# All low halves of the weights, and the key products of the decay levels, on VectorE

## The chip, the cores and the metric

One Trainium2 chip; the kernel runs on 8 of its cores, each with its own rows of the batch and no traffic between them. A core has five engines that run their own instruction queues in order: TensorE (PE; PEld are its weight loads), VectorE (DVE), ScalarE (ACT), GpSimd (POOL) and SyncE (SP), and 16 DMA engines. The metric is the device time of the slowest core, in us.

## The reference

One layer of a decoder step, for a prompt of 256 positions and 8 sequences of 4 new positions, all in float32:

```
u  = rms_norm(x) @ w_in            # 2048 -> q f i g (HGRN2, 8 heads of 128), q k v (16 / 4 heads of 64)
oa = hgrn2_scan(silu(q), log_f, (1-lb)*sigmoid(-f), i)   # decaying state per head
ob = sliding window attention, 128 back, relative bias, sinks, softmax
x  = x + concat([rms_norm(oa)*silu(g), ob]) @ w_out      # 2048 -> 2048
x  = x + (silu(h @ w_gate) * (h @ w_up)) @ w_down        # h = rms_norm(x), 2048 -> 5632 -> 2048
```

It returns both outputs, the new keys and values, and the states.

## The kernel before, in words

Each core holds 40 rows of its own (32 of the prompt, 8 of the samples; `OWN`), and, for the keys and states before them, more rows of the prompt. All weights pass through every core: 192 slabs of 128 x 2048 values, 1 MB each, in the order f, kv, qb, qa, g, i (slabs 0 to 43), `w_out` (44 to 59), gate and up in eight slabs a block of 512 columns (60 to 147), down (148 to 191).

TensorE multiplies in a rounded type, so each slab is split in two. ScalarE copies `raw` into `wh` (the rounded high half, `high(i)`, L559); then `wl = raw - wh` is the low half (`low(i)`), made by VectorE (L831) for 154 slabs and by GpSimd (L385) for the 38 slabs in `ON_POOL`: 16, 21, 24, 27, 30, 49, 53, 57, and every fourth from 65 to 181. TensorE multiplies the high half as soon as it is there (L1153, L1165, L1176, L1188) and then the low half (L1157, L1168, L1179, L1191), and raises `used`.

The buffers set the coupling: six of `raw`, three of `wh`, two of `wl`. SyncE's load of slab i waits for the low half of slab i - 6; `high(i)` waits until TensorE has used slab i - 3, `low(i)` until it has used slab i - 2. The low halves of each engine count on a semaphore of their own; `low_ready(i)` names the engine's semaphore and count.

The order of the work is written out by hand. Each engine runs a loop over the slabs; at step i it first does what `at(i)` (on TensorE `before(i)`) lists, then the slab. On VectorE `at(i)` has, at 16 to 24, the norms of keys and queries (L854, L860, L869, L872); at 29 and 31 the shift and division of the softmax; at 27, 31, 35, 39 and twice a feed-forward block the sum of a block's two parts (`block_sum`, L849, which waits for ScalarE's copy at L574); at 50 to 54 the scaling of the head outputs (L1048) and the split of the result (L1052), for which TensorE waits before slab 52; at 56 to 63 the sum with the residual (L1110, L1111); in the feed-forward the gate and the product with it (L1090, L1097).

The ten decay levels (two halves of the heads, five levels) run at steps 34 to 43. For each, TensorE sums (L1237), ScalarE takes the exponential (L708), VectorE multiplies the queries with it (L996) and GpSimd the keys (`level_keys`, L394); TensorE waits for both, transposes them (L1326) and multiplies (L1335). GpSimd's own list also has the bias (L498), its DMAs, and at 55 two products for the states of the samples (L526). Each entry of that list is reached only when the low halves ahead of it are done.

Of the kernel before, what the change touches and what calls it, by code (L numbers as in the profile page):

```python
# [75 lines left out]
PIECES = SLAB // BLK  # L76
RAW, WH, WL = 6, 3, 2


ON_POOL = sorted({16, 21, 24, 27, 30} | set(range(S_O + 5, S_FFN, 4)) | set(range(S_FFN + 5, N_SLABS - 8, 4)))  # L80

X2_ADD = [S_OC + n for n in (4, 6, 8, 10)]
X2_TURN = [S_OC + n for n in (5, 7, 9, 11)]
# [92 lines left out]
def layer_kernel(nc, x_a, x_b, x_own, cache_k, cache_v, state_in, gains_d, heads_d, lower_d, sinks_d, table_d, weights,  # L176
# [4 lines left out]
    with ExitStack() as ctx:  # L181
# [110 lines left out]
        raw_in = [ctx.enter_context(nc.semaphore(f"raw_in{i}")) for i in range(RAW)]  # L292
        first_in = [ctx.enter_context(nc.semaphore(f"first_in{k}")) for k in range(PIECES)]
        high_done = ctx.enter_context(nc.semaphore("high_done"))
        low_done = [ctx.enter_context(nc.semaphore(f"low_done_{e}")) for e in ("dve", "pool")]

        def low_ready(i):

            pool = i in ON_POOL
            return low_done[pool], sum((j in ON_POOL) == pool for j in range(i + 1))  # L300
        x_in = [s[f"x_in{i}"] for i in range(8)]

        def linker(eng, sem):
# [17 lines left out]
        @block.sync  # L321
        def _(sp):
            def load_x(i):
                q, t = divmod(i, 2)
                sp.dma_start(x_raw[t][q], (x_a, x_b)[t][:, 512 * q:512 * q + 512]).then_inc(x_in[i], 16)

            def load(i):

                if i >= RAW:
                    sp.wait_ge(*low_ready(i - RAW))  # L330
                sp.dma_start(raw[:, i % RAW, :], weights[i]).then_inc(raw_in[i % RAW], 16)

            def load_first(k):
                cols = slice(BLK * k, BLK * k + BLK)
                sp.dma_start(raw[:, 0, cols], weights[0][:, cols]).then_inc(first_in[k], 16)  # L335

            sp.dma_start(gains[:, :, :], gains_d).then_inc(s["gains_in"], 16)
            load_x(0)
            load_first(0)
            load_x(1)  # L340
            for k in range(1, PIECES):
                load_first(k)
            for i in range(1, 3):
                load_x(2 * i)
                load_x(2 * i + 1)
                load(i)
            load_x(6)
            load_x(7)
            sp.dma_start(const[:, :], c_all).then_inc(s["const_in"], 16)
            for i in range(3, N_SLABS):  # L350
                load(i)
                if i == 16:
                    sp.wait_ge(s["bias_set"], 2)
                    sp.dma_start(c_k, cache_k.rearrange("b s c -> s b c")).then_inc(s["cache_in"], 16)
                    sp.dma_start(c_v, cache_v.rearrange("b s c -> s b c")).then_inc(s["cache_in"], 16)
                k = i - 17
                if 0 <= k < KVH:

                    sp.wait_ge(s["line_out"], 32)
                    for at0, n, shift in ((0, OWN_P, 0), (OWN, A_PREV, A_PREV), (P, B_KEYS, WIN)):  # L360
                        src = bass.AP(bias_rows.tensor, G * k * OWN_P * LINE + LINE_TOP - shift,
                                      [[OWN_P * LINE, G], [LINE - 1, OWN_P], [1, n]])
                        sp.dma_start(bias[:, k, at0:at0 + n], src).then_inc(s["bias_in"], 16)

                    for b in range(SB):
                        for at0, n, shift in ((WIN * b, WIN, WIN), (SB * WIN + LS * b, LS, 0)):
                            src = bass.AP(bias_rows.tensor, G * k * OWN_P * LINE + LINE_TOP - shift,
                                          [[OWN_P * LINE, G], [LINE - 1, LS], [1, n]])
                            row = 32 * k + 16 * b
                            sp.dma_start(s_bias[row:row + 16, at0:at0 + n], src).then_inc(s["bias_in"], 16)  # L370

            for n in range(4):
                sp.wait_ge(s["y_done"], n + 1)
                sp.dma_start(y_out[:, BLK * n:BLK * n + BLK], x2[0:OWN, BLK * n:BLK * n + BLK]).then_inc(s["y_sent"], 16)
            sp.wait_ge(s["y_sent"], 16 * 4)

        @block.gpsimd
        def _(pool):
            link = linker(pool, s["seq_pool"])
            mul = nc.gpsimd.tensor_tensor  # L380

            def low(i):
                pool.wait_ge(high_done, i + PIECES)
                pool.wait_ge(s["used"], i - WL + 1)
                mul(wl[:, i % WL, :], raw[:, i % RAW, :], wh[:, i % WH, :].bitcast(F32), ALU.subtract).then_inc(low_done[1], 1)  # L385
                pool.wait_ge(*low_ready(i))

            def level_keys(u):

                half, lv = divmod(u, len(LEVELS))  # L390
                pool.wait_ge(s["e_exp"], u + 1)
                if u >= 2:
                    pool.wait_ge(s["lv_turned"], u - 1)
                mul(k_lv[0:OWN, u % 2, :], ka[0][0:OWN, BLK * half:BLK * half + BLK], w_lv[0:OWN, u % 2, :], ALU.mult)\  # L394
                    .then_inc(s["kw_done"], 1)
                pool.wait_ge(s["kw_done"], u + 1)

            nc.gpsimd.memset(ones[:, :], 1.0).then_inc(s["ones_set"], 1)
            nc.gpsimd.memset(table[:, :], NEG).then_inc(s["table_set"], 1)
# [63 lines left out]
            def at(i):  # L463
# [37 lines left out]
                if i == 32:  # L501
                    pool.wait_ge(s["pv_done"], 1)
                    nc.gpsimd.memset(qt_s, 0.0).then_inc(s["qts_zero"], 1)
                    pool.wait_ge(s["qts_zero"], 1)
                if 0 <= i - 34 < UNITS:
                    level_keys(i - 34)
                if i == 46:

                    pool.wait_ge(s["lv_turned"], UNITS)
# [27 lines left out]

            for i in range(S_QB, N_SLABS):
                at(i)
                if i in ON_POOL:  # L540
                    low(i)
            pool.wait_ge(s["st_out"], 16 * (1 + SB))
            pool.wait_ge(s["pool_outs"], 16 * 3)

# [278 lines left out]
        def _(dve):  # L823
# [3 lines left out]
            def low(i):  # L827
                dve.wait_ge(high_done, i + PIECES)
                if i >= WL:
                    dve.wait_ge(s["used"], i - WL + 1)  # L830
                tt(wl[:, i % WL, :], raw[:, i % RAW, :], wh[:, i % WH, :].bitcast(F32), ALU.subtract).then_inc(low_done[0], 1)  # L831

            def x_gains(i):
                q, t = divmod(i, 2)
# [71 lines left out]
            def at(i):  # L906
# [81 lines left out]
                if 0 <= i - 34 < UNITS:  # L988
# [4 lines left out]
                    dve.wait_ge(s["qa_done"], half + 1)  # L993
                    if u >= 2:
                        dve.wait_ge(s["lv_turned"], u - 1)
                    tt(q_lv[0:OWN, u % 2, :], qa[0:OWN, BLK * half:BLK * half + BLK], w_lv[0:OWN, u % 2, :], ALU.mult)\  # L996
                        .then_inc(s["qw_done"], 1)
                if 0 <= i - 38 < UNITS:

                    u = i - 38  # L1000
# [117 lines left out]
            for i in range(N_SLABS):  # L1118
                at(i)
                if i == S_FFN + 8:  # L1120
                    dve.wait_ge(s["rt2_done"], 1)
                    nc.vector.reciprocal(rs2[0:OWN], rs2[0:OWN]).then_inc(s["rstd2"], 1)
                    dve.wait_ge(s["rstd2"], 1)
                if i not in ON_POOL:
                    low(i)
                if i in Y_ADD:
                    y_block(Y_ADD.index(i))
            y_block(2)
# [3 lines left out]
        def _(pe):  # L1132
# [8 lines left out]
            def tiles_slab(i, q, out, rows):  # L1141
# [4 lines left out]
                for k in range(4):  # L1146
                    if i == 0:
                        pe.wait_ge(high_done, k + 1)
                    for t in range(2):
                        if i == 0 and k == 0:  # L1150
                            pe.wait_ge(s["xl_done"], t + 1)
                        for x in (xh, xl):
                            mm(out[t], x[t][:, 4 * q + k, rows[t]], hi[:, k, :], start=(q == 0 and k == 0 and x is xh), stop=False)  # L1153
                pe.wait_ge(*low_ready(i))
                for k in range(4):
                    for t in range(2):
                        ins = mm(out[t], xh[t][:, 4 * q + k, rows[t]], lo[:, k, :], start=False, stop=(q == 3 and k == 3))  # L1157
# [2 lines left out]
            def own_slab(i, q, b, slot=range(KD)):  # L1160
# [2 lines left out]
                pe.wait_ge(high_done, i + PIECES)  # L1163
                for k in range(4):
                    mm(bank[b][0:STAT, :], own_s[:, slot[4 * q + k], :], hi[:, k, :], start=(q == 0 and k == 0), stop=False)  # L1165
                pe.wait_ge(*low_ready(i))
                for k in range(4):
                    ins = mm(bank[b][0:STAT, :], own_s[:, slot[4 * q + k], :], lo[:, k, :], start=False, stop=(q == 3 and k == 3))  # L1168
                ins.then_inc(s["used"], 1)
# [1 line left out]
            def row_slab(i, stat, first):  # L1171
# [2 lines left out]
                pe.wait_ge(high_done, i + PIECES)  # L1174
                for n in range(4):
                    mm(bank[n][0:STAT, :], stat, hi[:, n, :], start=first, stop=False)  # L1176
                pe.wait_ge(*low_ready(i))
                for n in range(4):
                    ins = mm(bank[n][0:STAT, :], stat, lo[:, n, :], start=False, stop=False)  # L1179
                ins.then_inc(s["used"], 1)  # L1180
# [1 line left out]
            def column_slab(i, j, stat):  # L1182
# [3 lines left out]
                pe.wait_ge(high_done, i + PIECES)  # L1186
                for k in range(4):
                    mm(bank[n][0:STAT, :], stat[:, 4 * half + k, :], hi[:, k, :], start=False, stop=False)  # L1188
                pe.wait_ge(*low_ready(i))
                for k in range(4):  # L1190
                    ins = mm(bank[n][0:STAT, :], stat[:, 4 * half + k, :], lo[:, k, :], start=False, stop=(half == 1 and k == 3))  # L1191
                ins.then_inc(s["used"], 1)
# [413 lines left out]
```

## Time and profile before

| | us |
|---|---|
| median of 2 runs (744.18 to 745.71) | 744.94 |
| the profiled execution | 742.99 |
| its span on the slowest core, core 4 | 741.2 |
| spans of the 8 cores | 732.1 to 741.2 |

All rows below are of core 4. Times in them are us from the span's start, unless a column says ns. "x38" counts instructions, "wl<-raw,wh" names what is written and read, "40x512" is partitions by elements, and "<-ACT wh L559 63.2" names who ended an idle time. The DMA share is the mean busy share of the 16 DMA engines; PEclk is the granted share of TensorE's clock, 1.00 for 2.4 GHz and 0.50 for 1.2 GHz.

### The profile page before, as it was taken

How to read it: one execution, taken by the hardware profiler on the slowest of the kernel's cores; microseconds unless marked ns; L12 is line 12 of the kernel's file. 1: busy time of each engine (PE TensorE's matmuls, PEld its weight loads, DVE VectorE, ACT ScalarE, POOL GpSimd, SP SyncE). 2: the span in 40 equal slices, each digit the busy share in tenths (PEclk: the TensorE clock that was granted, in tenths of full speed). 3: DMA queues.
4: the chain of work that ended last, by engine and by line, in shares of the span. 5: the costliest groups of instructions: out<-in, count | busy, mean ns of one | idle time of the engine just before them, and what ended most of it. 6: DMA issues, size and time to landing. Idle time of an engine off the chain costs nothing.

```text
span 741.2 us, 6648 instructions; the slowest of 8 cores (732.1 to 741.2 us)
## 1 busy us (share of the span) xinstructions
PE 580.8 (78%) x2415; PEld 391.7 (53%) x2415; DVE 590.3 (80%) x382; ACT 466.5 (63%) x397; POOL 292.3 (39%) x113
## 2 busy tenths in 40 slices
PE   2789967798999998587778786868686878786875
PEld 1568644455777774354456454545454545453553
DVE  2988888976666865898898987788888887666687
ACT  2357576857466356566766666766676666666664
POOL 3795755372222112902434443242424242434310
PEclk9999989977899999989898998898998798999889
DMA  8995558976454477889899999999999999999993
GB/s 198 326 310 190 187 169 267 317 254 244 165 171 151 167 220 276 284 280 325 299 324 332 320 355 324 341 348 341 348 327 344 342 348 344 327 346 346 343 339 128
DMA packets 33576, 210.60 MB, mean 284 GB/s; under 512 B 5613, under 2 KB 6301, under 8 KB 9048
## 3 DMA queue, kind: packets, MB, share of 16 engines
q1 hardware_dynamic: 32168, 205.49, 82.3%
q0 software_dynamic: 1376, 4.69, 2.2%
q8 instruction: 19, 0.31, 0.2%
q14 instruction: 13, 0.11, 0.0%
HBM read 208.17 MB, written 2.90 MB: 285 GB/s over the span
## 4 chain that ended last, share of the span: by engine, by line
PE 29%; DMA 25%; DVE 22%; issue 9%; ACT 7%; POOL 5%; SPq 1%; DVEq 0%; POOLq 0%; ACTq 0%
DMA raw<-in_weights 24%; DVE wl L831 14%; PE bank L1153 7%; ACT wh L559 5%; POOL wl L385 5%; PE bank L1168 5%; PE bank L1157 4%; PE bank L1165 3%; DMA reg_h<-in_x_a 2%; DVE reg_h L933 1%; PE bank L1179 1%; PE bank L1217 1%; PE bank L1191 1%; SPq L335 1%; PE bank L1326 1%
## 5 line engine op out<-in xcount | busy, mean ns | idle before, releaser
L831 DVE TENSOR_TENSOR wl<-raw,wh 128x2048 fp32r<-128x2048 f32 x154 | 397.1, 2600 | 82.1 <-ACT wh L559 63.2
L559 ACT ACTIVATE wh<-raw 128x2048 fp32r<-128x2048 f32 x191 | 363.4, 1911 | 132.5 <-DMA raw<-in_weights 103.6
L385 POOL TENSOR_TENSOR wl<-raw,wh 128x2048 fp32r<-128x2048 f32 x38 | 175.9, 4628 | 301.3 <-ACT wh L559 233.3
L1168 PE MATMUL bank<-wl,own_s 128*104 128x512 f32 x448 | 144.8, 450 | 79.5 <-POOL wl L385 58.2
L1168 PEld LDWEIGHTS bank<-wl,own_s 128*104 128x104 f32 x448 | 81.0, 192 | 133.1 <-POOL wl L385 68.6
L1165 PE MATMUL bank<-wh,own_s 128*104 128x512 f32 x448 | 141.5, 443 | 1.0 <-ACT wh L559 1.0
L1165 PEld LDWEIGHTS bank<-wh,own_s 128*104 128x104 f32 x448 | 84.4, 192 | 35.5 <-issue 1.9
L1153 PE MATMUL bank<-wh,reg_x 128*128 128x512 f32 (+1 forms) x320 | 82.4, 412 | 17.9 <-ACT wh L552 13.4
L1153 PEld LDWEIGHTS bank<-wh,reg_x 128*128 128x128 f32 (+1 forms) x320 | 59.7, 190 | 35.5 <-ACT wh L552 13.4
L1179 PE MATMUL bank<-wl,reg_x 128*104 128x512 f32 x144 | 47.9, 462 | 24.9 <-POOL wl L385 23.1
L1157 PE MATMUL bank<-wl,reg_x 128*128 128x512 f32 (+1 forms) x160 | 41.8, 405 | 10.5 <-DVE wl L831 10.5
L1179 PEld LDWEIGHTS bank<-wl,reg_x 128*104 128x104 f32 x144 | 27.1, 198 | 41.1 <-POOL wl L385 26.7
L1176 PE MATMUL bank<-wh,reg_x 128*104 128x512 f32 x144 | 45.4, 443 | 3.3 <-DVE ga L849 3.3
L1097 DVE SCALAR_TENSOR_TENSOR ga<-ga,rs,qb 40x512 f32<-40x512 f32 x11 | 40.5, 3686 | 0.4
L1157 PEld LDWEIGHTS bank<-wl,reg_x 128*128 128x128 f32 (+1 forms) x160 | 29.3, 185 | 20.1 <-DVE wl L831 12.3
L1176 PEld LDWEIGHTS bank<-wh,reg_x 128*104 128x104 f32 x144 | 28.2, 197 | 15.1 <-DVE ga L849 3.7
L394 POOL TENSOR_TENSOR reg_s<-reg_h,qb 40x512 f32<-40x512 f32 x10 | 18.3, 1832 | 35.7 <-PE bank L1326 24.2
L574 ACT ACTIVATE parts<-bank 40x512 f32<-40x512 f32 x28 | 16.5, 589 | 16.5 <-PE bank L1168 16.2
L849 DVE TENSOR_TENSOR ga<-bank,parts 40x512 f32<-40x512 f32 x13 | 8.9, 681 | 15.9 <-ACT parts L574 10.5
L714 ACT ACTIVATE lv_t<-bank 128x320 f32<-128x320 f32 x10 | 4.3, 433 | 24.4 <-PE bank L1326 24.4
L1191 PE MATMUL bank<-wl,own_s 128*104 128x512 f32 x32 | 10.1, 440 | 9.6 <-DVE wl L831 8.5
L996 DVE TENSOR_TENSOR reg_h<-qa,qb 40x512 f32<-40x512 f32 x10 | 8.3, 828 | 8.7 <-PE bank L1326 7.3
(281 smaller groups left out, 557.0 us busy)
## 6 DMA issues: line engine op xcount, KB each, us to landing
raw<-in_weights SPq DMA_DIRECT2D x191, 1024.0 KB, 12.0
reg_h<-in_x_a SPq DMA_DIRECT2D x4, 256.0 KB, 10.8
raw<-in_weights SPq DMA_DIRECT2D x4, 256.0 KB, 10.8
reg_h<-in_x_b SPq DMA_DIRECT2D x4, 256.0 KB, 11.9
reg_s<-in_state_in POOLq DMA_DIRECT2D x2, 512.0 KB, 8.2
sample_state<-reg_s POOLq DMA_DIRECT2D x2, 512.0 KB, 10.4
const<-in_c_all SPq DMA_DIRECT2D x1, 769.0 KB, 16.8
reg_l<-in_lower POOLq DMA_DIRECT2D x1, 512.0 KB, 11.2
```

The costliest lines, as they stand in the source:

```text
L385: mul(wl[:, i % WL, :], raw[:, i % RAW, :], wh[:, i % WH, :].bitcast(F32), ALU.subtract).then_inc(low_done[1], 1)
L394: mul(k_lv[0:OWN, u % 2, :], ka[0][0:OWN, BLK * half:BLK * half + BLK], w_lv[0:OWN, u % 2, :], ALU.mult)\
L559: nc.scalar.activation(wh[:, i % WH, :], raw[:, i % RAW, :], ACT.Copy).then_inc(high_done, 1)
L831: tt(wl[:, i % WL, :], raw[:, i % RAW, :], wh[:, i % WH, :].bitcast(F32), ALU.subtract).then_inc(low_done[0], 1)
L1097: nc.vector.scalar_tensor_tensor(out=zu[0:OWN, c % 2, :], in0=zu[0:OWN, c % 2, :], scalar=rs2[0:OWN], in1=gs[0:OWN, c % 2, :], op0=ALU.mul ...
L1153: mm(out[t], x[t][:, 4 * q + k, rows[t]], hi[:, k, :], start=(q == 0 and k == 0 and x is xh), stop=False)
L1157: ins = mm(out[t], xh[t][:, 4 * q + k, rows[t]], lo[:, k, :], start=False, stop=(q == 3 and k == 3))
L1165: mm(bank[b][0:STAT, :], own_s[:, slot[4 * q + k], :], hi[:, k, :], start=(q == 0 and k == 0), stop=False)
L1168: ins = mm(bank[b][0:STAT, :], own_s[:, slot[4 * q + k], :], lo[:, k, :], start=False, stop=(q == 3 and k == 3))
L1176: mm(bank[n][0:STAT, :], stat, hi[:, n, :], start=first, stop=False)
L1179: ins = mm(bank[n][0:STAT, :], stat, lo[:, n, :], start=False, stop=False)
L1191: ins = mm(bank[n][0:STAT, :], stat[:, 4 * half + k, :], lo[:, k, :], start=False, stop=(half == 1 and k == 3))
```

## The change

All 192 low halves are made by VectorE, in its loop behind `at(i)`; GpSimd makes none, and `ON_POOL`, `low_ready` and the second semaphore go. The key product of a decay level follows the query product on VectorE. GpSimd keeps the rest of its list, and is no longer held in step by the slabs.

```diff
-ON_POOL = sorted({16, 21, 24, 27, 30} | set(range(S_O + 5, S_FFN, 4)) | set(range(S_FFN + 5, N_SLABS - 8, 4)))
...
-        low_done = [ctx.enter_context(nc.semaphore(f"low_done_{e}")) for e in ("dve", "pool")]
+        low_done = ctx.enter_context(nc.semaphore("low_done"))
...
                 if i >= RAW:
-                    sp.wait_ge(*low_ready(i - RAW))
+                    sp.wait_ge(low_done, i - RAW + 1)
...
-            def low(i):
-                pool.wait_ge(high_done, i + PIECES)
-                pool.wait_ge(s["used"], i - WL + 1)
-                mul(wl[:, i % WL, :], raw[:, i % RAW, :], wh[:, i % WH, :].bitcast(F32), ALU.subtract).then_inc(low_done[1], 1)
-                pool.wait_ge(*low_ready(i))
-
-            def level_keys(u):
...
-                if 0 <= i - 34 < UNITS:
-                    level_keys(i - 34)
...
-                if i in ON_POOL:
-                    low(i)
...
-                    tt(q_lv[0:OWN, u % 2, :], qa[0:OWN, BLK * half:BLK * half + BLK], w_lv[0:OWN, u % 2, :], ALU.mult)\
-                        .then_inc(s["qw_done"], 1)
+                    cols = slice(BLK * half, BLK * half + BLK)
+                    tt(q_lv[0:OWN, u % 2, :], qa[0:OWN, cols], w_lv[0:OWN, u % 2, :], ALU.mult).then_inc(s["qw_done"], 1)
+                    tt(k_lv[0:OWN, u % 2, :], ka[0][0:OWN, cols], w_lv[0:OWN, u % 2, :], ALU.mult).then_inc(s["kw_done"], 1)
...
-                if i not in ON_POOL:
-                    low(i)
+                low(i)
...
-                pe.wait_ge(*low_ready(i))
+                pe.wait_ge(low_done, i + 1)
```

## Rows read from the trace of the kernel before

**Rows 1.** The page's first part: busy us of each engine, share of the span, instructions.

```profile
PE 580.8 (78%) x2415; PEld 391.7 (53%) x2415; DVE 590.3 (80%) x382; ACT 466.5 (63%) x397; POOL 292.3 (39%) x113
```

**Rows 2.** Busy time in two stretches: PE, PEld, DVE, ACT, POOL; PEclk, DMA, GB/s.

```profile
180.00:265.00 85.00, 83.46 (x490) 64.91 (x491) 60.65 (x57) 45.35 (x54) 18.53 (x11) 0.91 0.50 167
...
450.00:722.00 272.00, 206.20 (x740) 133.91 (x739) 215.19 (x102) 181.89 (x116) 95.60 (x21) 0.89 1.00 341
```

**Rows 3.** Waits, 427 to 742 us: who for whom, us, times, longest.

```profile
ACT wh L559 <- DMA raw<-in_weights: 97.9, 93, 2.0
...
PE bank L1168 <- POOL wl L385: 37.5, 14, 3.5
...
PE bank L1179 <- POOL wl L385: 23.1, 8, 3.2
```

**Rows 4.** Timeline of ScalarE: start us, us, instruction, idle before it.

```profile
450.62 1.92 ACT L559 ACTIVATE wh<-raw 128x2048 fp32r<-128x2048 f32 x1 [1.06 <-DMA raw<-in_weights]
...
721.88 1.91 ACT L559 ACTIVATE wh<-raw 128x2048 fp32r<-128x2048 f32 x1 [0.41 <-DMA raw<-in_weights]
```

**Rows 5.** Groups of instructions by line and shape: busy us, mean ns, idle before.

```profile
L831 DVE TENSOR_TENSOR wl<-raw,wh 128x2048 fp32r<-128x2048 f32 x154 | 397.1, 2600 | 82.1 <-ACT wh L559 63.2 <-PE bank L1157 6.9 <-PE bank L1168 4.7
...
L385 POOL TENSOR_TENSOR wl<-raw,wh 128x2048 fp32r<-128x2048 f32 x38 | 175.9, 4628 | 301.3 <-ACT wh L559 233.3 <-PE bank L1168 60.1 <-PE bank L1179 7.9
...
L1097 DVE SCALAR_TENSOR_TENSOR ga<-ga,rs,qb 40x512 f32<-40x512 f32 x11 | 40.5, 3686 | 0.4
...
L394 POOL TENSOR_TENSOR reg_s<-reg_h,qb 40x512 f32<-40x512 f32 x10 | 18.3, 1832 | 35.7 <-PE bank L1326 24.2 <-ACT qb L708 11.2
...
L1090 DVE SCALAR_TENSOR_TENSOR qb<-qa,rs,parts 40x512 f32<-40x512 f32 x11 | 8.1, 736 | 0.0
```

**Rows 6.** Timeline of VectorE in five stretches.

```profile
144.77 0.68 DVE L869 TENSOR_TENSOR qb<-qb,qrs 40x512 f32<-40x512 f32 x1
...
177.83 2.28 DVE L831 TENSOR_TENSOR wl<-raw,wh 128x2048 fp32r<-128x2048 f32 x1
...
292.19 4.48 DVE L831 TENSOR_TENSOR wl<-raw,wh 128x2048 fp32r<-128x2048 f32 x2
...
296.60 0.48 DVE L1052 TENSOR_TENSOR own_s<-bank,own_s 128x320 fp32r<-128x320 f32 x1
...
310.11 5.89 DVE L831 TENSOR_TENSOR wl<-raw,wh 128x2048 fp32r<-128x2048 f32 x1
```

**Rows 7.** Timeline of GpSimd in two stretches.

```profile
145.47 4.54 POOL L385 TENSOR_TENSOR wl<-raw,wh 128x2048 fp32r<-128x2048 f32 x1 [9.33 <-ACT wh L559]
...
171.94 4.56 POOL L385 TENSOR_TENSOR wl<-raw,wh 128x2048 fp32r<-128x2048 f32 x1 [9.71 <-PE bank L1168]
...
301.21 7.72 POOL L526 TENSOR_TENSOR reg_h<-reg_h,const 8x1024 f32<-8x1024 f32 x2
...
309.00 4.85 POOL L385 TENSOR_TENSOR wl<-raw,wh 128x2048 fp32r<-128x2048 f32 x1
```

**Rows 8.** Groups of VectorE by line and shape, 107 to 180 us.

```profile
L831 DVE TENSOR_TENSOR wl<-raw,wh 128x2048 fp32r<-128x2048 f32 x12 | 30.6, 2561 | 7.2 <-ACT wh L559 3.8 <-PE bank L1168 3.4
...
L872 DVE TENSOR_TENSOR qa<-qb,heads 40x256 f32<-40x256 f32 x4 | 5.9, 1511 | 0.1
...
L869 DVE TENSOR_TENSOR qb<-qb,qrs 40x512 f32<-40x512 f32 x2 | 5.8, 2876 | 0.1
```

**Rows 9.** Busy time in four stretches, columns as in rows 2.

```profile
120.00:144.00 24.00, 15.28 (x59) 9.80 (x57) 23.65 (x19) 16.09 (x17) 9.90 (x4) 0.86 1.00 334
...
312.00:320.00 8.00, 3.94 (x11) 2.50 (x12) 6.57 (x5) 1.67 (x3) 1.85 (x1) 0.62 0.30 99
...
356.00:372.00 16.00, 11.30 (x38) 7.61 (x39) 13.80 (x7) 11.50 (x9) 7.73 (x2) 0.79 0.85 288
...
372.00:427.00 55.00, 45.63 (x197) 30.57 (x196) 51.51 (x42) 36.08 (x25) 21.57 (x6) 0.93 1.00 327
```

**Rows 10.** Line L849, until when VectorE sat idle before it: us, times.

```profile
  ACT parts L574: 17.6, 18
```

More of the change, by code:

```diff
@@ L294, in layer_kernel @@
         high_done = ctx.enter_context(nc.semaphore("high_done"))
-        low_done = [ctx.enter_context(nc.semaphore(f"low_done_{e}")) for e in ("dve", "pool")]
-        def low_ready(i):
-            pool = i in ON_POOL
-            return low_done[pool], sum((j in ON_POOL) == pool for j in range(i + 1))
+        low_done = ctx.enter_context(nc.semaphore("low_done"))
         x_in = [s[f"x_in{i}"] for i in range(8)]
@@ L380, in _ @@
             mul = nc.gpsimd.tensor_tensor
-            def low(i):
-                pool.wait_ge(high_done, i + PIECES)
-                pool.wait_ge(s["used"], i - WL + 1)
-                mul(wl[:, i % WL, :], raw[:, i % RAW, :], wh[:, i % WH, :].bitcast(F32), ALU.subtract).then_inc(low_done[1], 1)
-                pool.wait_ge(*low_ready(i))
-            def level_keys(u):
[L390 to L396, printed above, removed]
             nc.gpsimd.memset(ones[:, :], 1.0).then_inc(s["ones_set"], 1)
@@ L830, in low @@
                     dve.wait_ge(s["used"], i - WL + 1)
-                tt(wl[:, i % WL, :], raw[:, i % RAW, :], wh[:, i % WH, :].bitcast(F32), ALU.subtract).then_inc(low_done[0], 1)
+                tt(wl[:, i % WL, :], raw[:, i % RAW, :], wh[:, i % WH, :].bitcast(F32), ALU.subtract).then_inc(low_done, 1)
             def x_gains(i):
@@ L1165, in own_slab @@
                     mm(bank[b][0:STAT, :], own_s[:, slot[4 * q + k], :], hi[:, k, :], start=(q == 0 and k == 0), stop=False)
-                pe.wait_ge(*low_ready(i))
+                pe.wait_ge(low_done, i + 1)
                 for k in range(4):
@@ L1176, in row_slab @@
                     mm(bank[n][0:STAT, :], stat, hi[:, n, :], start=first, stop=False)
-                pe.wait_ge(*low_ready(i))
+                pe.wait_ge(low_done, i + 1)
                 for n in range(4):
@@ L1188, in column_slab @@
                     mm(bank[n][0:STAT, :], stat[:, 4 * half + k, :], hi[:, k, :], start=False, stop=False)
-                pe.wait_ge(*low_ready(i))
+                pe.wait_ge(low_done, i + 1)
                 for k in range(4):
```

## The prediction

> **What bounds the kernel now.** I read the engine totals first, then the kernel cut into stages, then the transfers inside the stages, then the two groups of subtractions. The totals name nobody: VectorE is busy 590.3 of 741.2 us, TensorE 580.8, GpSimd 292.3 [rows 1]. The stages differ. From 180 to 265 us TensorE computes for 83.46 of 85.00 us while the transfers are half idle [rows 2]: this stage ends when TensorE ends. From 450 to 722 us the 16 DMA engines are busy all the time at 341 GB/s [rows 2], and in the last 315 us ScalarE waited 93 times, 97.9 us in all, for a weight slab to land [rows 3]. There the pace is the transfers': the pass of ScalarE over slab 100 starts at 450.62 and that over slab 188 at 721.88, so 271.26 us for 88 slabs, 3.08 us a slab [rows 4]. A slab is 1 MB, and its load waits until the low half of six slabs earlier is done.
>
> Between these stand two stretches in which nobody is full: 107 to 180 us (slabs 16 to 32, five low halves on GpSimd) and 300 to 427 us (slabs 55 to 92, eight on GpSimd). What can be won lies there alone. Behind 427 us an earlier start is kept and nothing is added.
>
> **What a low half costs on either engine.** On GpSimd it takes 4628 ns in the mean (x38), on VectorE 2600 ns (x154) [rows 5]. The mean on VectorE mixes two kinds. Alone it takes 2.28 us, as at 177.83 [rows 6], and queued back to back 2.20 us each, as the two at 292.19 show with 4.48 us for both [rows 6]. Beside GpSimd it waits: the one that begins at 310.11 ends at 316.00, while GpSimd's low half runs from 309.00 to 313.85 [rows 6, 7]; it got its 2.15 us only after GpSimd had finished. So the two do not run side by side; one of them holds the other off. The same shows in other work: `zu` times `gs` (L1097) is 3686 ns where the like instruction at L1090 is 736 ns, on the same shape [rows 5], because it always falls beside GpSimd's slab; and of the two at L869, 5.8 us together [rows 8], one is 0.68 us, at 144.77 [rows 6], so the other was 5.1.
>
> So a slab on GpSimd takes some 4.5 us away from the pair, and on VectorE 2.2 us. The sum for VectorE's busy time is: plus 38 x 2.28 = 86.6 for the low halves; plus 10 x 0.68 = 6.8 for the key products (0.68 is what L869 takes alone on the same 40x512); minus 397.1 - 154 x 2.28 = 46.0 of blocked time at L831; minus 11 x (3.69 - 0.74) = 32.4 at L1097; minus some 17 for other held-off work, of which L869's 4.4 and L872's 4.3 (5.9 for four, less 4 x 0.41) are the largest pieces [rows 8]. That is 590.3 - 2.0: VectorE ends with about 588 us busy and 38 more slabs done. GpSimd drops to 292.3 - 175.9 - 18.3 = 98 [rows 1, 5].
>
> **Part 1, the low halves of slabs 16, 21, 24, 27, 30 (107 to 180 us).** I walked the slabs in VectorE's new order with the durations above and the waits of the code. Slab 19 ends at about 127.3, because the product in front of it (L860) is held off for less. Slab 24 is ready to start when its high half is made, at 141.5, and VectorE is free at 142.5: done at 144.8, where GpSimd ended at 145.47 + 4.54 = 150.01 [rows 7]. Slab 27 comes to 152.0. Slab 30 has to wait until TensorE is through with slab 28, which follows the attention scores and decays, and ends at 167.3 instead of 171.94 + 4.56 = 176.50 [rows 7]. Then come ScalarE's exponentials and the division of the softmax, and slab 31 ends at 172.5, against 177.83 + 2.28 = 180.11 [rows 6]. Gain 7.6 us; 10.5 if TensorE is granted its full 2.4 GHz here, where the share was 0.86 from 120 to 144 [rows 9]. From the other side, VectorE's queue alone gives 5 x 2.2 = 11.0 added and 4.4 + 4.3 + 3.2 = 11.9 of held-off time removed (the 3.2 from twelve at L831 with 30.6 us, less 12 x 2.28) [rows 8], so 0.9. I take 8, nearer to the walk, because the walk has the waits of TensorE and ScalarE in it; range 1 to 11. The slabs are there: from 120 to 144 us the DMA engines are full [rows 9], and by the walk each slab lands 2 to 6 us ahead of its use.
>
> **Part 2, the ten key products (180 to 265 us).** They go from GpSimd, where they took 1832 ns each [rows 5], behind VectorE's query product, 0.68 each. TensorE waits for both before it transposes, so the pair is ready after 1.4 instead of 1.8 us. Nothing comes of it: TensorE is busy 98% of this stage [rows 2]. The one counter that VectorE now raises alone delays nobody: SyncE's loads and TensorE took the slabs in order before, too. Cost and gain 0; VectorE has 24 us free here (60.65 of 85.00 busy) to hide 6.8. If that cover went, the price would be those 6.8 us. Part 1's 8 us pass through this stage unchanged.
>
> **Part 3, slabs 49, 53, 57 (265 to 316 us).** GpSimd is no longer held in step by its low halves, so its two products for the sample states (L526, 7.72 us for the two, two low halves of 2.15 in between, so 1.7 each [rows 7]) start when the statistics are ready, at 287, and no longer at 301. The second then holds off the scaling of the head outputs (L1048), right before the pair at 292.19, by about 1.5 us. And slab 53 is now ahead of the instruction at 296.60 (L1052) [rows 6] for which TensorE waits before slab 52: 2.2 us more. So TensorE begins slab 52 some 3.7 us later. It is given back at once: slab 56, which now ends at 316.00 behind L526 and slab 57, ends at 310.9. What counts is the load it releases, number 62.
>
> **Part 4, slabs 65 to 181 (316 us on).** In the feed-forward stage VectorE needs for eight slabs 8 x 2.2 + 2 x 0.68 + 2 x 0.74 + 0.32, with gaps 21 us, or 2.6 a slab, under the transfers' 3.08. So the transfers are never idle again once they are full. How long they were idle before is read off: 312 to 320 us 0.70 x 8 = 5.6; 356 to 372 us 0.15 x 16 = 2.4; 372 to 427 us nothing [rows 9]; and about 1 more in 300 to 312 and 320 to 356. That is 9.0 us. Off it goes 1.4 for part 3, whose later slab 51 delays load 57 by so much. Net gain 7.6; range 2 (if the slower rows of full share, 327 GB/s [rows 9], mean that these loads are slow for another reason) to 12 (if they reach 341). TensorE's waits for GpSimd's slabs behind 427 us, 37.5 us at L1168 and 23.1 at L1179 [rows 3], look like more, but there the next slab has not landed anyway.
>
> **The sum.** The profiled execution took 742.99 us, span 741.2 and 1.8 around it. 742.99 - 8 - 0 - 7.6 = 727.4. The median of the two runs shown is 744.94, 1.95 above the profiled one; the same distance gives 729.3. Forecast 729 us, 2.1% faster. A difference under 2% (730.0 us here) cannot be told from no change, so the forecast lies on that edge.
>
> **Rivals.** (a) The transfers take most of it back: part 1 is not passed on, because VectorE's order (a low half behind the softmax's waits at slabs 29 and 31) costs what the shorter slab gives, or part 4 gives 2 only. With 1 + 2 it is 742, with nothing 745. For it speak the full DMA engines at 120 to 144 and from 372 on; against it the idle 312 to 320, which ends exactly when GpSimd's slab 57 lets slab 56 go. Chance 0.26.
>
> (b) More than forecast: 11 and 12 in place of 8 and 7.6, 722 us, or 718 if the idle time before 300 us shrinks too. It needs TensorE at 2.4 GHz through 107 to 180 and 341 GB/s from 300 on. Chance 0.12.
>
> (c) Slower: VectorE becomes the bound, because the time that it loses at L831 and L1097 is its own and not GpSimd's doing. Then from 450 on it needs 215.19 / 88 = 2.45 a slab now [rows 2], plus a quarter of 2.28, 3.02, plus its waits for ScalarE's parts (17.6 us in 18 waits, 26 sums [rows 10], so 0.68 twice in eight slabs, 0.17), 3.19 against 3.08. That is 0.1 x 132 slabs = 14 us, and 5 x 2.2 = 11 in the first stretch: 745 + 25 = 770 us. It decides from the point where VectorE needs more than 3.08 us a slab. Against it stands the 2.15 us behind GpSimd's end. Chance 0.07. The Trainium skill (Perfetto Trace Analysis, Optimizing Scalar/DVE Operations) has both sides of this: a saturated VectorE may be relieved by handing work to GpSimd, but as the two share an SBUF read port it might not help. By its first half, with the 684 us that plain addition gives VectorE, the time would be this rival's; by its second, with which the 2.15 us of this trace agree, the forecast's.
>
> **Chances.** The forecast's own case, 722 to 736, has 0.55. The range for 8 in 10 reaches from (b) to nearly all of (a): 716 to 743. Below 730.0 lie 0.33 of that case and all of (b): 0.45. Within 2% lie the other 0.22 and (a): 0.48. Slower: 0.07.
>
> **What would show it.** L831 with x192 and a mean near 2.3 us; L1097 near 0.74; VectorE busy 575 to 600 and GpSimd near 98; slab 31's low half ending near 172; from 180 to 265 the same length, 8 us earlier; no DMA gap like that at 312; ScalarE waiting for slabs from about 300 on, 110 to 130 times; 3.08 us a slab to the end. Wrong would be the forecast if VectorE's low halves stayed at 2.6, if a new wait of TensorE for L831 appeared at slabs 16 to 31, or if the DMA engines were full at less than 341 GB/s from 300 on.

## The result, and the profile after

The changed kernel takes 737.91 us (median of 11 runs), the kernel before on the same chip 745.65 (10 runs). In some executions of either kernel one die shows a lower granted clock and a longer time (0.79 against 0.94 in one of 752.03 us); these medians hold all executions, while every ratio and every mean span below leaves those out. The ratio is 0.9885, 95% interval 0.9862 to 0.9907: 8.6 us or 1.15% faster, which is within 2%. The forecast was 729 in 716 to 743. The profiled execution took 734.44 us, its slowest core 732.7, against 742.99 and 741.2.

The rows below are of that core, core 0; its line numbers have moved (L831 is now L804, L996 is L970 and the key product behind it L971, L1097 is L1071, L1048 is L1022, L1052 is L1026, L526 is L501, L385 and L394 are gone). First the engine totals, in answer to [rows 1], then the groups by line and shape, in answer to [rows 5].

```profile
PE 572.9 (78%) x2415; PEld 371.2 (51%) x2415; DVE 588.9 (80%) x430; ACT 467.2 (64%) x397; POOL 92.7 (13%) x65
```

```profile
L804 DVE TENSOR_TENSOR wl<-raw,wh 128x2048 fp32r<-128x2048 f32 x192 | 446.6, 2336 | 97.4 <-ACT wh L532 69.2 <-PE bank L1141 8.5 <-PE bank L1130 6.9
...
L1071 DVE SCALAR_TENSOR_TENSOR ga<-ga,rs,qb 40x512 f32<-40x512 f32 x11 | 8.2, 745 | 0.4
...
L971 DVE TENSOR_TENSOR reg_s<-reg_h,qb 40x512 f32<-40x512 f32 x10 | 6.8, 676 | 0.0
```

VectorE makes 38 more low halves in 1.4 us less of its own time, at 2336 ns each, where it was 2600. Now the stretches of [rows 2] and [rows 9], the second shifted with its stage, with the same columns.

```profile
120.00:144.00 24.00, 16.51 (x66) 11.14 (x65) 23.59 (x23) 18.01 (x18) 7.27 (x5) 0.86 0.97 319
172.00:257.00 85.00, 80.07 (x465) 61.10 (x464) 60.61 (x67) 49.06 (x56) 0.20 (x1) 0.92 0.49 178
300.00:312.00 12.00, 10.66 (x38) 7.25 (x36) 8.96 (x6) 8.69 (x8) 0.00 (x0) 0.82 0.72 260
312.00:320.00 8.00, 6.57 (x32) 4.16 (x31) 7.97 (x8) 5.37 (x7) 0.00 (x0) 1.00 0.99 303
320.00:356.00 36.00, 27.78 (x106) 16.45 (x105) 33.54 (x30) 28.82 (x26) 0.00 (x0) 0.95 1.00 337
356.00:372.00 16.00, 14.94 (x66) 10.40 (x65) 15.84 (x17) 11.60 (x10) 0.82 (x1) 0.89 0.98 341
372.00:427.00 55.00, 44.33 (x180) 27.85 (x178) 49.99 (x46) 36.77 (x26) 1.90 (x3) 0.94 1.00 334
450.00:722.00 272.00, 193.59 (x734) 112.28 (x733) 220.66 (x124) 182.71 (x116) 0.00 (x0) 0.99 0.99 339
```

The gap of the DMA engines at 312 to 320 is closed (0.30 to 0.99), that at 356 to 372 too. But 300 to 312 now stands at 0.72, a new gap of 3.4 us; the kernel before had 0.94 there, as the same view of it shows:

```profile
300.00:312.00 12.00, 6.43 (x25) 3.79 (x24) 11.97 (x5) 7.80 (x8) 11.84 (x4) 1.00 0.94 321
...
320.00:356.00 36.00, 27.98 (x110) 17.38 (x108) 30.83 (x28) 27.39 (x28) 5.96 (x2) 0.94 0.99 334
```

Behind 450 us the rate is what it was (339 against 341 GB/s), TensorE's clock rose from 0.89 to 0.99 and its busy time fell by 12.6 us, and none of that shortens the stage. The pace of ScalarE, as in [rows 4], from slab 100 to slab 188:

```profile
442.58 1.92 ACT L532 ACTIVATE wh<-raw 128x2048 fp32r<-128x2048 f32 x1 [2.02 <-DMA raw<-in_weights]
...
714.44 1.91 ACT L532 ACTIVATE wh<-raw 128x2048 fp32r<-128x2048 f32 x1 [1.02 <-DMA raw<-in_weights]
```

That is 271.86 us for 88 slabs, 3.09 a slab. The waits behind 427 us, in answer to [rows 3], have the transfers' as before and VectorE's in the place of GpSimd's:

```profile
ACT wh L532 <- DMA raw<-in_weights: 94.0, 89, 2.4
...
PE bank L1141 <- DVE wl L804: 45.3, 49, 1.5
...
PE bank L1152 <- DVE wl L804: 25.7, 30, 1.2
```

These rows are one core's. A better measure of where the time went is the distance between the ends of low halves, read from the timelines of all eight cores. Means of the eight, in us; "start" is what stands before slab 12's end, and the last column is late_products, the best version of the experiments, on another chip:

```
low halves     before   after   after - before   forecast   late_products
12 to 31         80.9    75.6        -5.3           -8          73.6
31 to 48         99.5    99.1        -0.4            0          99.1
48 to 56         36.9    34.6        -2.3         ) -7.6        28.5
56 to 92        111.4   108.1        -3.3         )            111.0
92 to 184       285.3   285.7        +0.4            0         287.3
184 to the end   26.5    27.0        +0.5            0          26.5
```

That is 10.4 us less; the start took 1.2 more in this execution (it lies ahead of everything that the change touches), so the mean span fell by 9.3 us, from 737.3 to 728.0.

### The profile page after: what moved, and what is told of

It is laid out like the page before. It is cut to its first block, busy times and chain, and to the rows that moved or that the text cites. A ratio compares the mean times of both kernels' runs of the same rounds, so it can differ in the third digit from the quotient of the medians.

```text
span 732.7 us, 6635 instructions; the slowest of 8 cores (722.1 to 732.7 us)
## 1 busy us (share of the span) xinstructions
PE 572.9 (78%) x2415; PEld 371.2 (51%) x2415; DVE 588.9 (80%) x430; ACT 467.2 (64%) x397; POOL 92.7 (13%) x65
## 4 chain that ended last, share of the span: by engine, by line
DMA 34%; PE 26%; DVE 23%; ACT 9%; issue 6%; SPq 1%; DVEq 0%; ACTq 0%
DMA raw<-in_weights 33%; DVE wl L804 17%; PE bank L1126 8%; ACT wh L532 7%; PE bank L1130 4%; PE bank L1141 3%; PE bank L1138 1%; DVE reg_h L906 1%; DMA reg_h<-in_x_b 1%; PE bank L1164 1%; SPq L328 1%; PE bank L1190 1%; PE bank L1152 1%; PE bank L1149 1%; PE bank L1299 1%
## 5 line engine op out<-in xcount | busy, mean ns | idle before, releaser
L804 DVE TENSOR_TENSOR wl<-raw,wh 128x2048 fp32r<-128x2048 f32 x192 | 446.6, 2336 | 97.4 <-ACT wh L532 69.2
L1141 PE MATMUL bank<-wl,own_s 128*104 128x512 f32 x448 | 136.1, 427 | 74.5 <-DVE wl L804 73.3
L1141 PEld LDWEIGHTS bank<-wl,own_s 128*104 128x104 f32 x448 | 73.0, 178 | 134.3 <-DVE wl L804 114.1
L1138 PE MATMUL bank<-wh,own_s 128*104 128x512 f32 x448 | 134.9, 426 | 4.4 <-ACT wh L532 3.8
L1138 PEld LDWEIGHTS bank<-wh,own_s 128*104 128x104 f32 x448 | 77.4, 180 | 40.8 <-ACT wh L532 9.3
L1152 PE MATMUL bank<-wl,reg_x 128*104 128x512 f32 x144 | 42.7, 419 | 25.8 <-DVE wl L804 25.7
L1149 PE MATMUL bank<-wh,reg_x 128*104 128x512 f32 x144 | 40.7, 405 | 6.1 <-DVE ga L822 5.4
L1152 PEld LDWEIGHTS bank<-wl,reg_x 128*104 128x104 f32 x144 | 22.2, 171 | 45.6 <-DVE wl L804 40.2
L1149 PEld LDWEIGHTS bank<-wh,reg_x 128*104 128x104 f32 x144 | 23.7, 172 | 17.6 <-DVE ga L822 5.8
L970 DVE TENSOR_TENSOR reg_h<-qa,qb 40x512 f32<-40x512 f32 x10 | 6.8, 681 | 10.6 <-PE bank L1299 9.3
L1164 PE MATMUL bank<-wl,reg_x 128*104 128x512 f32 x32 | 9.4, 415 | 7.6 <-DVE wl L804 7.5
L1161 PE MATMUL bank<-wh,own_s 128*104 128x512 f32 x32 | 10.7, 462 | 2.9 <-DVE own_s L1026 2.9
L809 DVE TENSOR_TENSOR reg_s<-reg_h,gains 128x512 f32<-128x512 f32 x4 | 4.5, 1116 | 9.7 <-DMA reg_h<-in_x_a 9.7
L1164 PE MATMUL bank<-wl,own_s 128*104 128x512 f32 x32 | 10.0, 439 | 2.8 <-DVE wl L804 2.8
## 6 DMA issues: line engine op xcount, KB each, us to landing
reg_h<-in_x_a SPq DMA_DIRECT2D x4, 256.0 KB, 10.4
```

## Experiments

The theory to be tried: part 1 and part 3 fell short because GpSimd, no longer held in step by its slabs, runs its other work and copies into the wrong places. First rival: the walk (part 1's reckoning from slab to slab) was too fast, because TensorE runs at half its clock there. Second rival: the transfers take the rest back, whatever happens ahead of 316 us.

Each kernel was timed beside the kernel before on its chip. Beside the ratio (slowest core) the table has the mean span of the eight cores, averaged over the executions, less the same of the kernel before; the standard error of that difference is 0.3 to 0.7 us (0.9 for late_copies, 1.0 for half_after, 1.1 for moved_copies). It resolves more than the slowest core, whose span moves by several us with each execution's start.

```
kernel           ratio [95%]               mean span - before
early_only       0.9970 [0.9945, 0.9995]     -5.2
mid_only         0.9970 [0.9939, 1.0000]     -3.1
late_only        0.9968 [0.9947, 0.9988]     -2.7
repeat           0.9895 [0.9847, 0.9942]     -8.9
late_copies      0.9883 [0.9850, 0.9916]    -10.1
paced_mid        0.9874 [0.9831, 0.9916]    -11.4
paced            0.9804 [0.9773, 0.9836]    -13.9
moved_copies     0.9813 [0.9785, 0.9841]    -13.9
reordered        0.9817 [0.9771, 0.9864]    -13.4
late_products    0.9781 [0.9755, 0.9807]    -15.8
half_before      0.9656 [0.9622, 0.9690]    -25.3
half_after       0.9077 [0.9054, 0.9100]    -72.6
```

**One part alone.** Three kernels take slabs out of `ON_POOL` of the kernel before, and `repeat` is the changed kernel again.

```diff
 early_only: -ON_POOL = sorted({16, 21, 24, 27, 30} | set(range(S_O + 5, S_FFN, 4)) | set(range(S_FFN + 5, N_SLABS - 8, 4)))
             +ON_POOL = sorted(set(range(S_O + 5, S_FFN, 4)) | set(range(S_FFN + 5, N_SLABS - 8, 4)))
 mid_only:   +ON_POOL = sorted({16, 21, 24, 27, 30} | set(range(S_FFN + 5, N_SLABS - 8, 4)))
 late_only:  +ON_POOL = sorted({16, 21, 24, 27, 30} | set(range(S_O + 5, S_FFN, 4)))
```

> Only the low halves of slabs 16, 21, 24, 27 and 30 go to VectorE; the other 33 and the key products stay on GpSimd. Theory A (part 1 as the prediction had it: a shorter slab where GpSimd was waited for): 8 us off, 737.6 against 745.6, slab 31's low half ends near 172.5. Theory B (in the changed kernel slabs 32 to 48 came only 3 us earlier, so that is all that part 1 is worth): 742.5, slab 31 ends near 176.5. Theory C (what part 1 gains is lost again behind slab 50, where the transfers are the pace): 745.6, no change.

> Only the low halves of slabs 49, 53 and 57 go to VectorE; the other 35 and the key products stay on GpSimd. Theory A (as the prediction had parts 3 and 4: slab 57 on GpSimd keeps slab 56 and with it load 62 back, and this is the gap of the DMA engines at 312 to 320; the 5.6 us of it are won, 1.4 of them lost again): 4 us off the mean span, the gap gone. Theory B (the gain of the late slabs needs all three parts; a transfer that starts earlier here only waits later for a low half on GpSimd): 0 to 1 us off, with the idle time of the DMA engines moved to 325 to 372 us.

> Only the 30 low halves from slab 65 on go to VectorE; slabs 16 to 57 and the key products stay as before. Theory A (the prediction's rows: the gap of the DMA engines at 312 to 320 hangs on slab 57, which stays with GpSimd; only 356 to 372 and crumbs are won): 2.4 + 1 = 3.4 us off, 742.2. Theory B (the late slabs carry all of part 4): 7 to 8 us off, 738. Theory C (behind 427 us transfers are the pace, and 316 to 427 too): no change, 745.6.

> The changed kernel itself, unedited, on the chip of the three beside it, so that they can be set against it. Both theories: 0.985 to 0.991 of the time before, 7 to 11 us off; mean span of the eight cores 10 to 13 us off.

The parts are 5.2, 3.1 and 2.7 us of mean span, 11.0 together, and the whole change 8.9 (the 2.1 between them are about twice their error). So no part carries it all, the sizes are two thirds to three quarters of the forecast's (5.2 of 8, 5.8 of 7.6), and early_only lies between theories A and B by its mean span; its ratio is nearer to no change. late_only is theory A by size, but not by what was written for it: from slab 62 to slab 73 its cores gain as much as the changed kernel's (31.0 us, 30.6 there, 37.5 before, medians of the cores), and from 73 to 92 they lose 5.7 of the 6.5 again (61.8 against 56.1). The loads did not come earlier: counted from slab 12's low half, slab 73 lands after 259.1 us there and after 258.2 in the kernel before, means of the cores. The low halves only came closer behind their loads, and behind slab 73 the transfers are the pace. mid_only closes most of the gap at 312 to 320 (0.90), opens one at 300 to 312 (0.79), and with 3.1 us is nearer to theory A's 4 than to B's 1.

```profile
300.00:312.00 12.00, 8.74 (x23) 5.60 (x23) 7.90 (x6) 5.43 (x4) 0.00 (x0) 0.57 0.79 282
312.00:320.00 8.00, 6.66 (x31) 4.40 (x30) 7.97 (x6) 6.87 (x7) 0.00 (x0) 1.00 0.90 266
```

**Holding GpSimd in step.** Four kernels edit the changed one:

```diff
 paced, in GpSimd's loop behind at(i) (paced_mid: only 49, 53, 57):
+                if i in (16, 21, 24, 27, 30, 49, 53, 57):
+                    pool.wait_ge(low_done, i + 1)
 late_copies, in GpSimd's step 25, ahead of the copies (L476, L477):
+                    pool.wait_ge(low_done, 27)
 moved_copies: paced, and the copies leave step 25 for a step of their own:
+                if i == 33:
+                    pool.wait_ge(low_done, 35)
```

> The changed kernel, but GpSimd waits at the eight places where its low halves stood up to slab 57 until VectorE has made that low half, so that its other work and copies come as late as before. Theory A (part 1 fell short because GpSimd, no longer held in step, sends its copies of the caches and its products into the stretch before slab 31): 4 to 5 us off the changed kernel, 733 to 734; the copies at 145 to 155 instead of 126, loads 24 to 28 land 12 us after issue instead of 18, slab 31 ends near 172. Theory B (the walk of part 1 was too fast because TensorE is granted half its clock from 144 us on): 737 to 738 as the changed kernel, slab 31 near 176.

> The changed kernel, but the two copies of the caches alone wait for the low half of slab 26; GpSimd's products come early as they do there. Theory A1 (the copies among the loads of slabs 24 to 28 are the cause): as far as the paced kernel, 733 to 734. Theory A2 (GpSimd's products beside VectorE's slab 19 are the cause): 737 to 738, and slab 19 ends near 130 still. Theory B (TensorE's clock): 737 to 738.

> The changed kernel, GpSimd held in step at slabs 49, 53 and 57 alone. Theory A (what the pacing of all eight gave, lies in part 3: the two products of the sample states no longer fall beside the scaling of the head outputs and the pair of low halves behind it): 2 to 3 us off the changed kernel, slab 48 to slab 56 takes 32.3 us as in the paced kernel instead of 34.8. Theory B (it lies before slab 31, from the products and copies there): as the changed kernel, 34.8.

> The paced kernel, and the two copies of the caches go out only behind the low half of slab 34, where the DMA engines are half idle. Theory A (the copies among the loads of slabs 23 to 28 still cost something when they are paced): slab 12 to slab 31 takes 72 to 73 us as against 73.9 there, every core under 75, and the mean span is 15 us off the kernel before instead of 14. Theory B (paced copies cost nothing; slab 24 to 31 is TensorE's at its granted clock): 73.9 and 14 as there.

The pacing gives 5 us of mean span beyond the changed kernel, with not one instruction less: theory A of `paced`. That refutes the second rival, as time won ahead of 316 us reaches the end. And the first rival does not explain these 5 us: the granted clock from 144 to 172 us is 0.70 in `paced` as in the changed kernel. Three pieces can be told apart, in the stages as in the rows.

First, GpSimd's products at slab 18. In the changed kernel its product of the key decays (L450) and the sum of the bias (L475) follow each other beside VectorE's norm. The timelines of GpSimd and of VectorE in the changed kernel, start and duration in us:

```profile
120.54 3.91 POOL L450 TENSOR_TENSOR reg_h<-reg_h 128x1024 f32<-128x1024 f32 x1
124.53 1.67 POOL L475 TENSOR_TENSOR reg_s<-reg_s,ga 128x672 f32<-128x672 f32 x1
126.15 0.64 POOL L476 DMA_DIRECT2D k_old<-in_cache_k  x1
```

```profile
122.83 1.91 DVE L832 TENSOR_SCALAR qb<-qb,rs 40x512 f32<-40x512 f32 x1
124.78 1.97 DVE L833 TENSOR_TENSOR parts<-qb 40x512 f32<-40x512 f32 x1
```

and VectorE in `paced`, where L475 comes at 149.54:

```profile
126.60 1.91 DVE L834 TENSOR_SCALAR qb<-qb,rs 40x512 f32<-40x512 f32 x1
128.55 0.68 DVE L835 TENSOR_TENSOR parts<-qb 40x512 f32<-40x512 f32 x1
```

The second of the two is 1.97 beside GpSimd and 0.68 without it, and from slab 18 to slab 19 `paced` takes 6.4 us on every core, the changed kernel 7.7. The first is 1.91 in both, as L450 runs beside it in `paced` too; in the kernel before it is 0.48, and there the second is the long one:

```profile
122.39 0.48 DVE L859 TENSOR_SCALAR qb<-qb,rs 40x512 f32<-40x512 f32 x1
122.90 3.26 DVE L860 TENSOR_TENSOR parts<-qb 40x512 f32<-40x512 f32 x1
```

Set against 0.48 and 0.68, the pair of them is held off by 2.6 us in the kernel before, by 2.7 in the changed one and still by 1.4 in `paced` and the kernels built on it.

Second, the copies. Five kernels issue them among the loads of slabs 23 to 28 (the changed one at 126 us, `repeat`, early_only, paced_mid, half_after), nine later (the kernel before among them). With the early copies the loads land later on most cores: slab 26 lands 16.8 us behind slab 20's low half, which releases its load, in the median of the 40 cores, and 9.4 us in that of the 72 cores of the other nine; 33 of the 40 lie above the longest of the 72, 13.6. late_copies, which differs from the changed kernel in the time of the copies alone, has 9.2. On most cores the slabs still come in time, and slab 19 to slab 24 takes 17.0 us with early copies and with late ones. A low half has to wait where slab 23 is late already: it lands some 6 to 10 us behind the end of slab 18's low half as a rule, but over 18 us behind it on 8 of the 40 cores, and on the 72 never over 12.3. ScalarE on core 1 of `repeat`:

```profile
143.00 1.91 ACT L532 ACTIVATE wh<-raw 128x2048 fp32r<-128x2048 f32 x1 [6.82 <-DMA raw<-in_weights]
```

From slab 19 to slab 24 the three cores of `repeat` on which this happens take 21.6 to 22.2 us, the others 17.0 to 18.0. The copies are 0.5 MB, an estimated 1.5 us at the 334 GB/s of [rows 9], so their bytes do not explain it; what does, and why slab 23 is late on some cores only, was not found. late_copies shows that this alone is worth little in the time of the kernel (0.9883 against 0.9885 and 0.9895; 1.2 us of mean span, about its error): A1 as put was wrong. Nor is there more to be had by moving the copies behind slab 34: moved_copies is `paced` (B).

Third, slab 52. In the changed kernel GpSimd's two products for the sample states run beside VectorE's scaling of the head outputs; in `paced` they come behind it. GpSimd and VectorE in the changed kernel, then VectorE in `paced`:

```profile
284.08 5.79 POOL L501 TENSOR_TENSOR reg_h<-reg_h,const 8x1024 f32<-8x1024 f32 x2 [18.75 <-DVE ors L827]
```

```profile
288.26 2.69 DVE L1022 TENSOR_TENSOR qb<-qb,ors 40x1024 f32<-40x1024 f32 x1
```

```profile
290.54 1.22 DVE L1024 TENSOR_TENSOR qb<-qb,ors 40x1024 f32<-40x1024 f32 x1
```

paced_mid takes 31.8 us from slab 48 to slab 56, where the changed kernel has 34.6: theory A, and 2.5 us of mean span.

**The order at slab 53.** `reordered` is `paced` with the low half of the head outputs ahead of slab 53, and late_products is that with GpSimd's two products later:

```diff
 reordered, VectorE:
-                if i == 54:
+                if i == 53:
                     dve.wait_ge(s["mixh_done"], 2)
 late_products, GpSimd's step 55, ahead of the products (L501):
+                    pool.wait_ge(low_done, 67)
```

> The paced kernel, and VectorE makes the low half of the head outputs, for which TensorE waits before slab 52, ahead of the low half of slab 53 as before the change. Theory A (the place behind slab 53 costs 2.2 us on the path of TensorE, as part 3 had it, and the transfers pass an earlier start on): slab 48 to slab 56 takes 30 us instead of 32.3, and the whole 1 to 2 us less than the paced kernel. Theory B (given back at once, because slab 53 is late by as much): 32.3 and no difference in the whole.

> The reordered kernel, and GpSimd's two products for the sample states wait for the low half of slab 66. In the reordered kernel they fell beside the low half of slab 54 (two in 6.63 us instead of 4.5), so the order gave nothing. Theory A (this collision took the 2.1 us back): the pair takes 4.5 us, slab 48 to slab 56 takes 29.6 us instead of 31.7, and the mean span is 15 to 16 us off the kernel before instead of 13 to 14. Theory B (the transfers take it back between slabs 56 and 92): 29.6 too, but 13 to 14 us off the mean span. Theory C (something else holds slab 54): 31.7.

`reordered` gave nothing: 31.7 us against 32.1, theory B by its number, but not for B's reason. Low half 54 and 55 together took 6.63 us there, since the two products now fell beside them, and 3 x 2.28 when they were sent behind slab 66. VectorE in `reordered`, then in late_products:

```profile
297.72 6.63 DVE L806 TENSOR_TENSOR wl<-raw,wh 128x2048 fp32r<-128x2048 f32 x2 [1.54 <-PE bank L1166]
```

```profile
295.39 6.83 DVE L807 TENSOR_TENSOR wl<-raw,wh 128x2048 fp32r<-128x2048 f32 x3
```

Slab 48 to slab 56 then takes 28.5 us, 1.1 less than theory A put down. Theory A's collision is shown; of its gain the stretch from 56 to 92 takes 1.8 back (111.0 against 109.2), as theory B had it. This is the best version by its ratio and its mean span, 732.76 us and 0.9781, though on another chip, and the intervals of `paced`, moved_copies and `reordered` overlap its own.

The rest of the gain goes with TensorE's clock. Its first matmuls at slab 52, in the changed kernel and in late_products:

```profile
298.60 2.04 PE L1161 MATMUL bank<-wh,own_s 128*104 128x512 f32 x4 [2.86 <-DVE own_s L1026]
300.43 1.91 PE L1164 MATMUL bank<-wl,own_s 128*104 128x512 f32 x4
```

```profile
295.52 1.18 PE L1164 MATMUL bank<-wh,own_s 128*104 128x512 f32 x4 [1.42 <-DVE own_s L1029]
296.54 1.08 PE L1167 MATMUL bank<-wl,own_s 128*104 128x512 f32 x4
```

Four matmuls take 1.91 us or 1.08, the two levels of 1.2 and 2.4 GHz; the granted share from 284 to 300 us is 0.71 in the one and 1.00 in the other. `reordered`, though, waited only 1.43 us there on its slowest core and still ran slab 52 at the lower level (1.87 and 1.91 us). late_products has both levels in one execution: behind the same wait of 1.42 to 1.43 us, the second four matmuls of slab 52 take 1.08 us on core 2 and 1.91 on cores 1 and 3. Those two cores take 29.5 and 29.7 us from slab 48 to slab 56, the six at the higher level 28.2. So the level is worth some 1.4 us here, and the wait right ahead of the slab does not settle it; what does was not found.

**The transfers taken away.** From slab 60 on only half of each slab is loaded, in the kernel before and in the changed one; all computation stays, on what stood in the other half of the buffer before.

```diff
-                sp.dma_start(raw[:, i % RAW, :], weights[i]).then_inc(raw_in[i % RAW], 16)
+                n = SLAB if i < S_FFN else SLAB // 2
+                sp.dma_start(raw[:, i % RAW, 0:n], weights[i][:, 0:n]).then_inc(raw_in[i % RAW], 16)
```

> The kernel before, but from slab 60 on each load brings only the first half of a slab's columns (the other half of the buffer keeps what was there, so the output is not the reference's); every computation is still made on whole slabs. It takes the transfers away as the pace of the feed-forward stage. Theory A (a slab on GpSimd holds VectorE off as long as it runs: eight slabs cost the pair 2 x 4.6 + 6 x 2.2 + 3.2 = 25.6 us, 3.2 a slab): hardly faster, 735 to 745. Theory B (VectorE loses only its own 2.15 us now and then, and the pair is nearly as fast as VectorE alone): 2.6 a slab, 690 or less.

> The changed kernel with the same halved loads. Theory A (from 316 us on the transfers alone are the pace; VectorE needs 21 us for eight slabs, 2.6 a slab): 0.45 us off for each of some 125 slabs, 680 to 685, so 55 to 60 us less than the halved kernel before. Theory C (VectorE with all 192 low halves is itself near the bound, rival (c)): 720 to 738. Theory B: 680 to 690, as the halved kernel before.

722.20 us with GpSimd's slabs and 680.12 without: 42 us, where with whole loads the same change gave 8.6. In the profiled executions 34 us of it fall between slabs 92 and 184, in the mean of the cores. Busy time from 500 us on, half_before, then half_after:

```profile
500.00:640.00 140.00, 108.75 (x411) 68.31 (x410) 129.42 (x60) 100.48 (x67) 65.07 (x13) 0.94 0.59 181
```

```profile
500.00:600.00 100.00, 81.65 (x321) 50.82 (x320) 96.07 (x60) 79.14 (x54) 0.00 (x0) 0.97 0.70 201
```

VectorE is busy 92% and 96% of the time, with the DMA engines at 0.59 and 0.70. From slab 100 to slab 180 the pair takes 2.88 us a slab, VectorE alone 2.51, and with whole loads both take 3.08. half_after is at theory A's lower end by its time (the 55 to 60 us below half_before became 42, as half_before was faster than put down there), and rival (c) is refuted: VectorE has 0.57 us a slab in hand. half_before lies between its theories: the pair is dearer than VectorE alone, but by 3.0 us for eight slabs, not by the 4.6 of its theory A. A slab on GpSimd costs the pair 4.0 us by this (23.0 for eight, less six times 2.51, for two), where the prediction had 4.5. GpSimd's low halves are then longer too; the group of half_before by line and shape:

```profile
L386 POOL TENSOR_TENSOR wl<-raw,wh 128x2048 fp32r<-128x2048 f32 x38 | 188.8, 4968 | 268.5 <-ACT wh L560 118.6 <-PE bank L1169 106.2 <-PE bank L1180 43.5
```

The Trainium skill (Perfetto Trace Analysis, Optimizing Scalar/DVE Operations) reminds that GpSimd and VectorE share an SBUF read port, where it suggests GpSimd as relief for a saturated VectorE. The trace agrees that it need not help: with halved loads the relief costs 42 us of 722. Which port the two wait for, no run here shows.

## Why the prediction was right or wrong

**What bounds the kernel** was right. The 3.08 us a slab at 339 to 341 GB/s behind 450 us are the transfers': halving them takes it to 2.51. One of the prediction's own signs of being wrong did come: ahead of 450 us the DMA engines were full at less than 341 GB/s, 337 from 320 to 356 us and 334 from 372 to 427. The kernel before had 334 and 327 there, so the change did not bring this.

**The cost of a low half** was right: 2.34 us in the mean on VectorE, forecast 2.3; the key product (L971) takes 0.68, forecast 0.68; L1071 takes 745 ns where L1097 took 3686; VectorE alone needs 2.51 us a slab, forecast 2.6; VectorE is busy 588.9 us (forecast 588), GpSimd 92.7 (forecast 98). ScalarE waited for a slab 106 times from 300 us on (95 before), where 110 to 130 were forecast.

**Part 1** failed in its size: 8 us were put down, 7.6 of them by the walk. The stage from slab 12 to slab 31 shortened by 5.3 us on the mean core of the profiled execution; in `repeat`, with three cores delayed by the copies, it took 77.6 us, 3.2 less than the profiled kernel before on the other chip. The failed assumption is that VectorE's other work would be held off for less: the walk took slab 19 to end at 127.3, where it had ended at 129.3, and it ended at 129.9 on core 0; from slab 12 on it takes 29.7 us in both kernels (medians of the cores). GpSimd's list moved forward with its slabs gone, so that its two products held off VectorE's norm by 2.7 us, as its one product had by 2.6. With GpSimd held in step the stage is 7.0 us shorter, near the walk, and 1.4 us of the norm's delay are left in it. From slab 24 to slab 31 the changed kernel takes 28.4 us, 0.7 more than the walk; the granted clock is 0.70 there (144 to 172 us; 0.76 before). Whether the clock is the cause of these 0.7 was not tried.

**Part 2** was right: 99.5 us before, 99.1 after, and 99.7 in early_only, which keeps the key products on GpSimd.

**Part 3** named the right mechanism and missed its size. L501 runs beside L1022, slab 53 stands ahead of L1026, and TensorE begins slab 52 4.5 us later, counted from the end of slab 48's low half (22.5 us behind it on core 0, 18.0 before on core 4; forecast 3.7). But "it is given back at once" failed: slab 56 was to come 5.1 us earlier, and 48 to 56 shortened by 2.3 only. TensorE's wait of 2.86 us ahead of slab 52 was followed by half its clock.

**Part 4** closed the gaps that it named, and the step that failed is that their idle time comes off whole: 9.0 less 1.4. By the shares, 0.06 x 12 + 0.70 x 8 + 0.01 x 36 + 0.15 x 16 = 9.1 us stood idle before, and 0.28 x 12 + 0.01 x 8 + 0.02 x 16 = 3.8 after (nothing from 320 to 356). 5.3 us were won. The term that was too small is the 1.4 for part 3: the new gap at 300 to 312 is 3.4 us, and it is gone in late_products (1.00 there on core 2), where slab 52 is not held up. The stages have 5.6 for parts 3 and 4, forecast 7.6.

So the sum is 5.3 + 0.4 + 5.6 where 8 + 0 + 7.6 were put down, less 0.9 behind slab 92, less 1.2 of the start. Of the 15.6 us that the sum took off, 8.6 came: the time lies in the range because the range took in most of rival (a), not because parts 1, 3 and 4 were sized rightly. Rival (a) was right that the transfers take some back, and late_only shows how; it was not this that made the main difference. The case that came is "within 2%", which had a chance of 0.48.

## What to carry to other kernels

Work that is taken off an engine with an in-order queue also takes away what paced the rest of its list: look up where each remaining instruction and copy will now run, and beside what, before counting the gain, and put in a wait on a constant count where it lands badly. A stage bound by transfers hides what a better split of the engines is worth; halving the loads shows it (42 us here against 8.6). Where the parts of a change are a few us each, the mean span of the cores and the distances between like instructions on each core tell them apart long before the slowest core's time does.

## What the runs showed of the hardware

TensorE's granted clock rose from 0.90 to 0.94 in the mean of the cores with the late slabs on VectorE (late_only 0.941, against 0.907 in early_only and 0.900 in mid_only): with it, TensorE's waits behind 427 us became more and shorter. At the line of gate and up (L1168, now L1141) it waits for low halves 49 times, at most 1.5 us and 45.3 in all, where it was 14 times for GpSimd, up to 3.5 us and 37.5 in all [rows 3], and 6 times for VectorE, 4.1 in all. The higher clock gave nothing there, since the transfers were the pace.

Two copies of 248 KB each, issued from GpSimd's queue amid the loads, went with loads that landed some 7 us later: slab 26's 16.8 us behind its release in the median of 40 cores, 9.4 where the copies came later, and on 33 of the 40 later than on any core of those kernels. It cost time only where it met a load that was needed sooner, some 10 us late on 8 of the 40.
